# A hybrid decoder layer on eight cores: products, norms and adds change engines, the first experts' weights are loaded in two lots, and the down projection is split

### Which function is being tuned?

```python
h = rmsnorm(x, g_mix); proj = h @ w_in          # -> q | k | v | lx | lg
attn = sliding_window_attention(rope(q), rope(k), v, sinks)      # window 128, 8 heads, 2 kv heads
lx = causal_depthwise_conv(lx, conv_w, conv_b)  # width 4
# RG-LRU, r and i are sigmoids of block-diagonal products of lx
a = exp(-8 * r * softplus(-lam)); bterm = sqrt(1 - a * a) * i * lx
lru = scan(h_t = a_t * h_{t-1} + bterm_t) * gelu(lg)
x = x + concat(rmsnorm(attn, g_attn_out), rmsnorm(lru, g_lru_out)) @ w_out
h2 = rmsnorm(x, g_ffn)                          # top-1 of 4 groups, then top-2 of 8 experts in it
x = x + sum_e combine[:, e] * ((silu(h2 @ w_gate[e]) * (h2 @ w_up[e])) @ w_down[e])
gate = sigmoid(rmsnorm(x, g_ple) @ w_ple_gate)
x = x + gate * (p @ w_ple_proj)
out = rmsnorm(x, g_final)
```

### What does the change do?

- `hbk`, the scaling of the input tile, goes from VectorE to GpSimd.
- `bterm`, the product of the LRU term, goes from GpSimd to VectorE; `asq`, a squared, goes from GpSimd to ScalarE, which computes it as an exponential of twice the argument.
- `h2v`, the norm h2, is done by VectorE for all 16 tiles (before, GpSimd did tiles 0 to 7 in `h2bk`), one step later than before.
- `zadd` of the last stage goes from GpSimd to VectorE.
- At step 36 GpSimd issues the weights of expert 0, at step 37 those of expert 1; the rest of experts 2 and 3 follows when all h2 stores have landed.
- The down projection is split in halves of 128 tokens, with the next transposes between them.
- The order of the pieces within a step changes on all engines; of that the lists of SyncE and GpSimd are shown.

```diff
@@ -395,14 +392,14 @@
                 sp.dma_start(out=brt, in_=brt_d.partition_broadcast(P)).then_inc(*laterL.do(4))
                 sp.dma_start(out=cst, in_=cst_d).then_inc(*laterL.do(5))
                 for s in range(-4, 44):
+                    if 0 <= s - 25 < 16:
+                        store_x(s - 25)
+                    if 0 <= s - 22 < 16:
+                        load_r(s - 22)
+                    if 0 <= s - 27 < 16:
+                        store_h(s - 27)
                     if 8 <= s + 8 < 32:
                         load_x(s + 8)
-                    if 0 <= s - 20 < 16:
-                        load_r(s - 20)
-                    if 0 <= s - 24 < 16:
-                        store_h(s - 24)
-                    if 0 <= s - 23 < 16:
-                        store_x(s - 23)
 
 
                 def load_gu(E):
...
@@ -770,22 +767,22 @@
                                                 rhs=hTs[s % 2][:, c, :], start=(c == 0), stop=(c == 7))
                         ins.then_inc(*e_.do(2 * s + fp))
 
-                def down(s):
+                def down(s, h):
                     kind, j = STEPS[s]
                     wd_ = wds[j % NWD] if kind == "b" else wov_d
-                    pe.wait_ge(*e_hd.at(2 * s + 1))
-                    if kind == "b":
-                        ld, n = d_land(j)
-                        pe.wait_ge(*ld.at(n))
-                    for h in range(2):
-                        for dh in range(2):
-                            k = 2 * s + h
-                            if k > 0:
-                                pe.wait_ge(*(e_ya if dh == 0 else e_yv).at(k - 1))
-                            for fc in range(4):
-                                ins = pe.matmul(bank(6 + dh), lhsT=hid[s % 2][:, fc, h * P:(h + 1) * P],
-                                                rhs=wd_[:, fc, dh * 512:(dh + 1) * 512], start=(fc == 0), stop=(fc == 3))
-                            ins.then_inc(*e_d.do(2 * k + dh))
+                    if h == 0:
+                        pe.wait_ge(*e_hd.at(2 * s + 1))
+                        if kind == "b":
+                            ld, n = d_land(j)
+                            pe.wait_ge(*ld.at(n))
+                    for dh in range(2):
+                        k = 2 * s + h
+                        if k > 0:
+                            pe.wait_ge(*(e_ya if dh == 0 else e_yv).at(k - 1))
+                        for fc in range(4):
+                            ins = pe.matmul(bank(6 + dh), lhsT=hid[s % 2][:, fc, h * P:(h + 1) * P],
+                                            rhs=wd_[:, fc, dh * 512:(dh + 1) * 512], start=(fc == 0), stop=(fc == 3))
+                        ins.then_inc(*e_d.do(2 * k + dh))
 
                 def ptrans(i):
                     pe.wait_ge(*p16L[i % 3].at(i // 3))
...
@@ -798,14 +795,17 @@
                 etrans(0)
                 for s in range(NS):
                     gateup(s, 0)
+                    if s > 0:
+                        down(s - 1, 0)
                     if s + 1 < NS:
                         etrans(s + 1)
                     if s > 0:
-                        down(s - 1)
+                        down(s - 1, 1)
                     gateup(s, 1)
                     if 0 <= s - 8 < NT:
                         ptrans(s - 8)
-                down(NS - 1)
+                down(NS - 1, 0)
+                down(NS - 1, 1)
 
 
                 def ztr(i):
...
@@ -890,6 +890,14 @@
                     if u >= 3:
                         act.wait_ge(*l_scan.at(u - 3))
                     act.activation(A[u % 3], ra, AF.Exp, scale=der[:, u % 4, 0:1], bias=der[:, u % 4, 0:1]).then_inc(*l_ea.do(u))
+
+                def asq(u):
+                    act.wait_ge(*l_ra.at(u))
+                    if u >= 4:
+                        act.wait_ge(*l_st.at(u - 4))
+                        if u >= 20:
+                            act.wait_ge(*l_y.at(u - 20))
+                    act.activation(M[u % 4], ra, AF.Exp, scale=der[:, u % 4, 1:2], bias=der[:, u % 4, 1:2]).then_inc(*l_a2.do(u))
 
                 def root(w):
                     k = (2 * w) % 4
...
@@ -1071,10 +1081,11 @@
                 ehT(0)
                 for s in range(NS):
                     silu(s, 0)
+                    if s > 0:
+                        ycopy(s - 1, 0)
                     if s + 1 < NS:
                         ehT(s + 1)
                     if s > 0:
-                        ycopy(s - 1, 0)
                         ycopy(s - 1, 1)
                     silu(s, 1)
                     if 0 <= s - 8 < NT:
...
@@ -1145,12 +1156,6 @@
                 dve.memset(ones1, 1.0).then_inc(*cdo())
                 dve.memset(qtr, 0.25).then_inc(*cdo())
                 dve.memset(state, 0.0).then_inc(*cdo())
-
-                def hbk(n):
-                    dve.wait_ge(*n_rs.at(n))
-                    if n >= 2:
-                        dve.wait_ge(*n_tr.at(n - 2))
-                    dve.tensor_scalar(hb[n % 2], xn[n % 4], ssn[n % 4][:, 2:3], None, ALU.mult).then_inc(*n_hb.do(n))
 
                 def conv(u, b):
                     cc, blk = u % 4, u // 4
...
@@ -1182,6 +1187,11 @@
                         dve.wait_ge(*l_scan.at(u - 3))
                     dve.scalar_tensor_tensor(U[u % 3], gi[u % 2], 1.0, cv[u % 2], ALU.add, ALU.mult).then_inc(*l_uu.do(u))
 
+                def bterm(u):
+                    dve.wait_ge(*l_sr.at(u // 2))
+                    dve.wait_ge(*l_uu.at(u))
+                    dve.tensor_tensor(U[u % 3], U[u % 3], M[u % 4], ALU.mult).then_inc(*l_bt.do(u))
+
                 def scan(u):
                     cc = u % 4
                     if 16 <= u < 20:
...
@@ -1314,11 +1324,12 @@
 
                 def h2v(i):
                     dve.wait_ge(*t_rs.at(i))
-                    dve.wait_ge(*h2S[i % 2].at(i // 2 - 1))
+                    if i >= 2:
+                        dve.wait_ge(*h2S[i % 2].at(i // 2 - 1))
                     for hf in range(2):
                         sl = slice(hf * 512, (hf + 1) * 512)
                         dve.scalar_tensor_tensor(h2b[i % 2][:, sl], xr[i % 4][:, sl], sst[i % 4][:, 2:3], gbc2[:, sl], ALU.mult, ALU.mult
-                                                 ).then_inc(*t_hv.do(2 * (i - NHP) + hf))
+                                                 ).then_inc(*t_hb.do(2 * i + hf))
 
                 def gfold(c):
 
...
@@ -1401,60 +1412,60 @@
                 dve.tensor_scalar(maskb[0], maskf, 8.0, None, ALU.mult).then_inc(*cdo())
                 assert nc_[0] - 1 == C_MASK0, nc_[0]
                 for s in range(-4, 44):
+                    if 0 <= s - 26 < 16:
+                        h2v(s - 26)
...
@@ -1647,6 +1658,14 @@
                     dve.wait_ge(*z_pp.at(k))
                     dve.tensor_tensor(sg[k % 4], sg[k % 4], bank(5 + k % 3), ALU.mult).then_inc(*z_mul.do(k))
 
+                def zadd(k):
+                    i, dh = k // 2, k % 2
+                    sl = slice(dh * 512, (dh + 1) * 512)
+                    dve.wait_ge(*z_mul.at(k))
+                    dve.wait_ge(*(z_h3d if i % 2 else z_h3).at(i // 2))
+                    dve.wait_ge(*z_sq.at(i))
+                    dve.tensor_tensor(xt[i][:, sl], xt[i][:, sl], sg[k % 4], ALU.add).then_inc(*z_add.do(k))
+
                 def zfin(i):
                     if i == 0:
                         dve.wait_ge(*gfinL.at(0))
...
@@ -1662,9 +1681,12 @@
                         if s % 2:
                             zcast(s + 2)
                     if 0 <= s - 1 < NT:
+                        zadd(2 * (s - 1))
                         zmul(2 * (s - 1) + 1)
                     if 0 <= s - 4 < NT:
                         zfin(s - 4)
+                    if 0 <= s - 1 < NT:
+                        zadd(2 * (s - 1) + 1)
 
             @block.gpsimd
             def gpsimd(pool):
...
@@ -1683,6 +1705,12 @@
                 def nrs(n):
                     pool.wait_ge(*n_sq.at(n))
                     rstd(ssn[n % 4], float(D), 1, n_ms, n_rs, n)
+
+                def hbk(n):
+                    pool.wait_ge(*n_rs.at(n))
+                    if n >= 2:
+                        pool.wait_ge(*n_tr.at(n - 2))
+                    pool.tensor_scalar(hb[n % 2], xn[n % 4], ssn[n % 4][:, 2:3], None, ALU.mult).then_inc(*n_hb.do(n))
 
                 def ors(i):
                     pool.wait_ge(*o_as.at(i))
...
@@ -1808,14 +1809,13 @@
                     ld, n = d_land(E)
                     pool.dma_start(out=wds[E % NWD], in_=wall_d[E, :, 8192:12288].rearrange("p (c d) -> p c d", c=4)).then_inc(*ld.do(n))
 
-                def first_experts():
-
-                    pool.wait_ge(*l_lg.at(15)); pool.wait_ge(*q_q.at(15)); pool.wait_ge(*q_kv.at(16)); pool.wait_ge(*q_tq.at(16))
-                    pool.wait_ge(*l_y.at(15)); pool.wait_ge(*l_st.at(31))
-                    for E in range(NWG):
-                        load_gu(E)
-                        if E < NWD:
```

(160 more changed lines are left out.)

67 lines of the change are left out of this document (20 added, 47 removed).

### What does the profiler show before the change?

How to read it: one execution, slowest core, us unless ns; L and a number is a source line. 1 busy time by engine, 2 the same in 40 slices (tenths; PEclk the granted TensorE clock), 3 DMA queues, 4 the chain that set the end, 5 groups by cost and what they waited for, 6 DMA issues and landing times.

```text
span 1481.5 us, 26088 instructions; the slowest of 8 cores (1450.0 to 1481.5 us)
## 1 busy us (share of the span) xinstructions
PE 1093.0 (74%) x7882; PEld 711.3 (48%) x7882; DVE 743.3 (50%) x1195; ACT 658.2 (44%) x1073; POOL 684.7 (46%) x842
## 2 busy tenths in 40 slices
PE   2545477789888887215979999989998999494872
PEld 1222234445555554204757667756775766362331
DVE  2888878789999864145112222212221222025994
ACT  3766657778776741000333333323332333134772
POOL 2466554446887632112334444434443444113996
PEclk9666678799999978555999999999999999797996
DMA  9987899988888439930599999998999899947632
GB/s 196 172 127 124 135 141 130 149 135 132 127 129 142 116 107 161 190 69 17 134 206 207 214 209 226 199 228 208 201 183 232 195 190 189 212 157 271 227 129 100
DMA packets 72374, 244.99 MB, mean 165 GB/s; under 512 B 23722, under 2 KB 30634, under 8 KB 53680
## 3 DMA queue, kind: packets, MB, share of 16 engines
q0 software_dynamic: 46288, 135.65, 57.2%
q1 hardware_dynamic: 25952, 107.67, 22.2%
HBM read 426.49 MB, written 104.86 MB: 359 GB/s over the span
## 4 chain that ended last, share of the span: by engine, by line
PE 41%; DMA 17%; DVE 16%; issue 12%; ACT 7%; POOL 5%; DVEq 1%; ACTq 0%; POOLq 0%; SPq 0%
PE ps L769 18%; DMA sb_R<-h2scr,sb_R 7%; PE ps L786 6%; DMA h2scr<-sb_R 5%; PE ps L487 4%; DVE sb_R L1168 4%; POOL sb_R L1923 3%; DMA sb_R<-wall,sb_R 2%; PE ps L747 2%; ACT sb_R L1050 2%; DMA sb_R<-w_in 2%; PE ps L618 2%; DVE sb_R L1259 1%; ACT sb_R L1063 1%; DVE sb_R L1164 1%
## 5 line engine op out<-in xcount | busy, mean ns | idle before, releaser
L769 PE MATMUL ps<-sb_R 128*128 128x256 bf16 x3008 | 352.6, 276 | 12.7 <-DMA sb_R<-wall,sb_R 10.3
L769 PEld LDWEIGHTS ps<-sb_R 128*128 128x128 bf16 x3008 | 296.1, 99 | 68.3 <-issue 14.1
L1877 POOL DMA_INDIRECT yscr<-sb_R x94 | 94.8, 1008 | 342.9 <-DVE sb_R L1616 267.3
L1608 DVE TENSOR_TENSOR sb_R<-sb_R,ps 128x512 bf16<-128x512 f32 x94 | 64.6, 688 | 302.7 <-PE ps L769 238.6
L786 PE MATMUL ps<-sb_R 128*128 128x512 bf16 x752 | 179.8, 381 | 33.8 <-ACT sb_R L1063 32.1
L1616 DVE COPY sb_R<-ps 128x512 f32<-128x512 f32 x94 | 65.1, 692 | 207.0 <-PE ps L786 186.5
L1056 ACT ACTIVATE sb_R<-ps 128x512 f32<-128x512 f32 x94 | 56.2, 598 | 229.8 <-PE ps L769 217.3
L1050 ACT COPY sb_R<-ps 128x1024 bf16<-128x1024 bf16 x94 | 91.0, 1015 | 150.4 <-PE ps L747 147.0
L786 PEld LDWEIGHTS ps<-sb_R 128*128 128x128 bf16 x752 | 68.2, 97 | 125.2 <-issue 59.9
L1862 POOL DMA_INDIRECT sb_R<-h2scr,sb_R x94 | 97.7, 1039 | 52.4 <-DVE sb_R L1589 27.3
L477 PE MATMUL ps<-sb_R 128*128 128x128 bf16 x256 | 30.1, 290 | 99.9 <-DVE sb_R L1153 70.4
(11 more groups left out here) (252 smaller groups left out, 2181.6 us busy)
## 6 DMA issues: line engine op xcount, KB each, us to landing
sb_R<-wall POOLq DMA_DIRECT2D x63, 1024.0 KB
wbf<-wall POOLq DMA_DIRECT2D x33, 1024.0 KB, 25.2
sb_R<-wbf SPq DMA_DIRECT2D x33, 1024.0 KB
sb_R<-xin SPq DMA_DIRECT2D x48, 512.0 KB, 11.7
sb_R<-yscr SPq DMA_DIRECT2D x16, 1024.0 KB, 5.9
xscr<-sb_R SPq DMA_DIRECT2D x16, 512.0 KB
sb_R<-xscr SPq DMA_DIRECT2D x16, 512.0 KB, 6.1
out<-sb_R SPq DMA_DIRECT2D x16, 512.0 KB, 2.7
```

The source lines that it names most:

```text
L769: ins = pe.matmul(bank(b)[:, q * 256:(q + 1) * 256], lhsT=w_[:, c, f * P:(f + 1) * P], rhs=hTs[s % 2][:, c, :], start=(c == 0), stop=(c == 7))
L1877: pool.indirect_dma_start(y_d, bass.IndirectOffsetOnAxis(ap=didx[:, blk:blk + 1], axis=0), Yb[k % NY], None, bounds_check=breg(2 * T_OWN - ...
```

### How long did it take before?

| | before |
|---|---|
| median time | 1481.53 us (1479.19 to 1507.07) |
| profiled execution | 1483.39 us, span of the slowest core 1481.5 us |
| span of the other cores | 1450.0 to 1477.8 us |
| busy over the span | PE 74%, PEld 48%, DVE 50%, ACT 44%, POOL 46% |

### Did it help?

Faster: a run takes 3.6% less time than it did.

| | before | after |
|---|---|---|
| median time, us | 1481.65 | 1427.49 (1424.21 to 1432.23) |
| ratio to before, 95% interval | | 0.9642 [0.9606, 0.9679] |
| span of the slowest core, us | 1481.5 | 1425.1 |

On a second chip the changed kernel took 1417.29 us for 1476.01, a ratio of 0.9594 [0.9568, 0.962].

The account below looks back on a forecast made before the run. The prediction took DMA queues to bound the end of mixing, PE's wait for ScalarE's copy to cost the expert stage, and VectorE to be busiest in mixing: 1481 - 33 - 18 + 5 = 1435 us, range 1390 to 1485.

Parts of the forecast that it names:

- The end of mixing: End of token mixing, bound by DMA queues: 43 of 79 us of h2 stores remain, 36 go, 33 kept.
- the later h2 norm: End of token mixing: the h2 norm comes one step later, costing a few us, so 33 us are kept of 36.
- The expert steps: Expert stage: most of PE's 32.1 us wait for ScalarE's output copy is covered; 18 us less, as weights are near.
- The last stage: Last stretch: 32 adds move to VectorE, whose own operations should speed up without GpSimd beside them; even.
- Mixing: Token mixing, VectorE busiest: input norm lost, a product per step and some 11 us of h2 norm gained; 5 us more net.
- The way named as the strongest to a slower kernel: Input-norm loop in mixing: about 3 us longer per tile, 80 to 100 us in all, about 1515 us; slower overall 0.13.

### Why was the prediction right?

The forecast was 46 us less, and 54 were measured. The main cause of the gain is the end of mixing: with eleven 1 MB weight loads issued ahead, the last three h2 stores in the chain took 79.1 us, and with five of the loads moved behind them and nothing else changed they took 46.6. That kernel had a ratio of 0.9788 [0.9741, 0.9835] to the kernel before, which is 31 us (24 to 38) of 1479.54 and the largest part of the gain; the split down projection alone is worth 15 us and the moved adds alone 9.5.

- The end of mixing, forecast 36 us less with 3 taken back by the later h2 norm. With the loads in two lots as the only change the stretch from the last scan to the dispatch fell by 33.2 us (98.4 to 65.2), in the whole change by 26.6. The mechanism and the way of counting were right: by six of eleven loads 43 of the 79 us of stores were to remain, and 46.6 did. The 3 us were too few: the new order takes back 6.6. The traces show two places for them, neither tried by itself. Behind the last long store the changed kernel has 16.7 us of work on the last tiles, the kernel with the loads alone 4.4; and the load of the last input tile, which the new order issues two steps later, is waited for 11.1 to 14.8 us for 1.9 to 5.5. With no load ahead of the stores the changed kernel's stretch fell from 71.5 to 46.7 us, so with six loads ahead it is they, and not the chain of adds and transposes alone, that set it. The Trainium skill, "DMA: Bandwidth & Descriptors", section "Queues, rings and completion order", says that each DMA engine takes turns between its queues packet by packet; the traces agree in that a 256 KB store on another queue than the loads went through beside them, but in 21 to 36 us for 2.33 alone.
- The expert steps, forecast 18 us less. TensorE's wait for ScalarE's copy ahead of the second half of the down projection did vanish (33.8 to 1.3 us), and 15 us of it came back as waits for gathers, 4 as waits for weights. In the median core 13.4 us are left and on the slowest one 18.2 (648.4 to 630.2); the split as the only change gave a ratio of 0.9898, 15 us. The step held, and so did the caution that transfers are near.
- The last stage, forecast even, since VectorE's own operations were to gain what the 32 adds cost. It fell by 9.8 us, and by the same with the adds moved alone (132.6 to 122.8). For VectorE's busy time the forecast was near: the adds cost 22.0 us, the two sums gained 17.7 and the final norm 1.9. The step that failed is that it looked at VectorE alone and put the wait for GpSimd, which was busy 103.4 of the 131 us, at nothing: before the final norm VectorE sat idle 10.4 us for GpSimd's reciprocal root, after it 1.5. GpSimd lost the adds and also makes that root one step earlier; the two were not tried apart. The Trainium skill, "SBUF — State Buffer", section "Who interferes with whom", says that a VectorE instruction with two inputs in SBUF contends with a GpSimd instruction that reads SBUF. The trace agrees: in the kernel before, the sums of two SBUF operands took 1.28 to 1.29 us ahead of GpSimd's first add and 2.34 beside it, and on average 1931 and 1747 ns with the adds for 1279 and 1286 without, while the product with an operand in PSUM stayed at 681.
- Mixing, forecast 5 us more. It took 6.9 us less up to the last scan. The step that failed is the account by VectorE's busy time alone, in which the norm (0.8 us out) and the product (0.7 us in) cancel. What counted in the early steps is where the norm of the input tile stands: in the kernel before TensorE waited for it 70.4 us, though it takes 0.8 us, and VectorE was idle ahead of it for 0.1 us in all; so the norm was late by what stood ahead of it in VectorE's order. With only the norm put back on VectorE, the changed kernel lost 15 us in the early steps and 18 us in all (1435.17 for 1417.29). Its first query then started at 195.8 us for 188.8 in the kernel before, so the other moves together cost some 7 us in these steps, which the norm's move more than pays. They were not tried one by one.
- The way named as the strongest to a slower kernel, a loop of transposes, copy, square and norm that grows by 3 us per tile. GpSimd's norm did take 2.9 us, near the estimate of 3 to 4, but the wait of TensorE for it fell to 40.8 us: the loop was not what held the early steps.

In the median core two small terms, mixing and the last stage, came out 12 and 10 us better than forecast and the two large ones 6 and 5 us worse. That the forecast time missed by only 8 us is in part luck, since these misses offset each other.

### What carries over to other kernels?

When a small store ends a stage, look at what bulk loads are issued just before it and how idle the next stage leaves the DMA queues: five of eleven loads moved behind the store were worth 31 us here, and the other six only 5 more, because the next stage's first gather then stood behind them all. The price of an operation in a busy, ordered engine is not its own duration alone but also where it stands in the order, so a move to an engine that is 3.7 times slower at it can win. And when work moves between two engines, count both: what is left on the receiving engine can run faster if it was contending with that work, and the engine that is relieved can deliver sooner what the other waits for.

### What was not expected of the hardware?

Taking 32 adds of 1625 ns from GpSimd cost VectorE only 687 ns each, and its two sums of SBUF operands dropped by a quarter to a third, from 1747 and 1931 to 1286 and 1279 ns. The scaling of 1024 float32 columns to bfloat16 took 2933 ns on GpSimd against 790 on VectorE.
